# A decoder step on eight cores: weight panels loaded one by one, and prompt scores in three rounded passes

### What does this kernel compute?

```python
def cross_attend(h, k, v, w_q, w_o):
    Bn, L, _ = h.shape
    q = (h @ w_q).reshape(Bn, L, N_XHEADS, XHEAD_DIM)          # 4 heads of 256
    s = jnp.einsum('blhd,bmhd->bhlm', q, k).astype(jnp.float32) * (XHEAD_DIM ** -0.5)
    p = jax.nn.softmax(s, axis=-1).astype(v.dtype)
    o = jnp.einsum('bhlm,bmhd->blhd', p, v).reshape(Bn, L, D_MODEL)
    return o @ w_o

# in run_trunk, for the layer; D_MODEL 1024, D_FF 4096, N_MEM 256
x = x + mixer_block(rmsnorm(x, norm_mix_g), ...)   # w_in, four branches, gates, w_mix_out
x = x + cross_attend(rmsnorm(x, norm_x_g), mem_k, mem_v, w_xq, w_xo)
x = x + jnp.square(jax.nn.relu(rmsnorm(x, norm_ffn_g) @ w_ff1)) @ w_ff2
```

### What does the change do?

Each weight panel from the fifth on is loaded by itself, and its load waits only for the panel that stood in the same half of the home. The keys are copied in float32r by ScalarE in two halves, behind value panels 0 and 1 (k_hi); VectorE subtracts the rest in two halves, within the branch products (k_lo). Each query tile is copied in float32r by ScalarE (q_hi), and VectorE subtracts the rest (q_lo), which is what now marks the query unit's bank as free. The scores are q_hi x k_hi + q_hi x k_lo + q_lo x k_hi. The new key tile lies over staging tiles of the branches, so its first write waits for states_packed.

```diff
@@ -167,7 +167,7 @@
     x_d = dram_in("x", [2, P, KT // 2, TX])
     first_d = dram_in("first", [2, 4, P, KT // 2 * P])
     mem_d = dram_in("mem", [P, KT, N_MEM])
-    weights_d = dram_in("weights", [N_PAIRS - 2, P, 2 * KT * P])
+    weights_d = dram_in("weights", [N_PAIRS - 2, 2, P, KT * P])
     cols_d, mats_d = dram_in("cols", [P, N_COLS]), dram_in("mats", [P, N_MATS])
     kc_d, vc_d = dram_in("k_cache", [P, KT, N_MEM]), dram_in("v_cache", [P, MT, D_MODEL])
     gain_d = dram_in("norm_f", [P, D_MODEL])
@@ -234,21 +234,30 @@
     gates = wide[:, :].rearrange("p (i t) -> p i t", t=T)
     probs = wide[:, 2048:3072].rearrange("p (h m) -> p h m", h=HEADS)
     probs_t = wide[:, 3072:4096].rearrange("p (i t) -> p i t", t=P)
-    a_ext, b_ext, d_ext = sb("a_ext", [P, CT, EXT_A]), sb("b_ext", [P, CT, EXT_B]), sb("d_ext", [P, CT, EXT_D])
-    sig = sb("sig", [P, 2, TX])
+    stage_cols = (CT * EXT_A, CT * EXT_B, CT * EXT_D, 2 * TX, CT * T, 2 * (TX - B_COL), CT * T, CT * LEN_D)
+    stage_bytes = [-(-4 * n // 32) * 32 for n in stage_cols]
+    stage_at = place["mem_pair"] - sum(stage_bytes)
+
+    def staged(i, n):
+
+        return nc.alloc_sbuf_tensor_at(f"staged{i}", [P, n, stage_cols[i] // n], F32,
+                                       offset=stage_at + sum(stage_bytes[:i]))
+
+    a_ext, b_ext, d_ext, sig = staged(0, CT), staged(1, CT), staged(2, CT), staged(3, 2)
+    pooled, bh, bb, conv = staged(4, CT), staged(5, 2), staged(6, CT), staged(7, CT)
+
+    keys_pair = nc.alloc_sbuf_tensor_at("keys_pair", [P, 2, KT, N_MEM], F32R, offset=stage_at)
+    q_hi = nc.alloc_sbuf_tensor_at("q_hi", [P, KT, TOK], F32R, offset=place["gated"])
+    q_lo = nc.alloc_sbuf_tensor_at("q_lo", [P, KT, TOK], F32R, offset=place["merged"])
     win = sb("win", [P, 2, EXT_A])
-    pooled = sb("pooled", [P, CT, T])
-    bh, bb = sb("bh", [P, 2, TX - B_COL]), sb("bb", [P, CT, T])
     b_tmp = sb("b_tmp", [P, 3, LEN_B])
     states = b_tmp[:, :, :].rearrange("p i t -> p (i t)")[:, 0:STATES]
     keys_own = win[:, :, :].rearrange("p i t -> p (i t)")[:, 0:KT * OWN_MEM].rearrange("p (k t) -> p k t", k=KT)
-    conv = sb("conv", [P, CT, LEN_D])
     dn = sb("dn", [P, CT, T])
     cv, cu = sb("cv", [P, CT, T]), sb("cu", [P, CT, T])
     ln_sq = sb("ln_sq", [P, CT, T])
     v_tok, vs_tok = sb("v_tok", [P, CT, P]), sb("vs_tok", [CT * DEC_L, P])
     v_short = sb("v_short", [P, CT * DEC_L])
-    q = gated[:, :, :, :].rearrange("p s b t -> p (s b) t")
     q_s = sb("q_s", [P, KT, 32])
     soft = sb("soft", [P, 4, HEADS + 1])
     probs_s = sb("probs_s", [P, N_MEM])
@@ -275,7 +284,7 @@
     inv_count = mat("inv_count", CT * LEN_A).rearrange("p (g c) -> p g c", g=CT)
 
     first_in = [sem(f"first_in{j}") for j in range(3)]
-    home_in = [sem(f"home_in{i}") for i in range(HOMES)]
+    home_in = [[sem(f"home_in{i}_{j}") for j in range(2)] for i in range(HOMES)]
     x_in, x_in2, mem_got, cols_in, mats_in, mats_in2 = sem("x_in_sem"), sem("x_in2"), sem("mem_got"), sem("cols_in"), sem("mats_in"), sem("mats_in2")
     gains_in = sem("gains_in")
     kc_in, vc_in, outs = sem("kc_in"), sem("vc_in"), sem("outs")
@@ -301,6 +310,7 @@
         "conv_ready", "d_sum", "d_xc", "d_sqd", "d_var", "d_std", "dn_ready", "d_out"))
     merged_ready = sem("merged_ready")
     x1_sq, x1_sum, x1_std, h2_ready = sem("x1_sq"), sem("x1_sum"), sem("x1_std"), sem("h2_ready")
+    k_hi, k_lo, q_rounded = sem("k_hi"), sem("k_lo"), sem("q_rounded")
     scored, max_ready, exp_ready, p_ready, p_turned, pt_ready = (sem(n) for n in (
         "scored", "max_ready", "exp_ready", "p_ready", "p_turned", "pt_ready"))
     ss_max, ss_exp, ss_ready = sem("ss_max"), sem("ss_exp"), sem("ss_ready")
@@ -337,8 +347,10 @@
         return home(at // 2)[:, (at % 2) * KT * P:(at % 2 + 1) * KT * P]
 
     def has_come(panel):
-        i = PANEL_OF[panel] // 2
-        return home_in[HOME_OF[i]], 16 * TURN_OF[i]
+        i, j = divmod(PANEL_OF[panel], 2)
+        if i < 2:
+            return home_in[i][0], 16
+        return home_in[HOME_OF[i]][j], 16 * (TURN_OF[i] - (HOME_OF[i] < 2 and j == 1))
 
     def memory_weights(j):
 
@@ -367,11 +379,10 @@
 
         @block.sync
         def _(sp):
-            def home_is_free(i):
+            def home_is_free(i, j):
 
                 if BEFORE[i] is not None:
-                    for j in range(2):
-                        sp.wait_ge(*has_left(2 * BEFORE[i] + j))
+                    sp.wait_ge(*has_left(2 * BEFORE[i] + j))
                 if i < F1_PAIR or BEFORE[i] is not None and BEFORE[i] >= F1_PAIR:
                     return
                 if HOME_OF[i] == HOME_KEYS:
@@ -388,8 +399,10 @@
                     sp.wait_ge(*is_done(("v", KT - 1)))
 
             def pair(i):
-                home_is_free(i)
-                sp.dma_start(home(i), weights_d[i - 2]).then_inc(home_in[HOME_OF[i]], 16)
+                for j in range(2):
+                    home_is_free(i, j)
+                    part = slice(j * KT * P, (j + 1) * KT * P)
+                    sp.dma_start(home(i)[:, part], weights_d[i - 2, j]).then_inc(home_in[HOME_OF[i]][j], 16)
 
             half = KT // 2
 
@@ -406,8 +419,8 @@
             first(0, [1], first_in[1])
             first(0, [2, 3], first_in[2])
             sp.dma_start(x[:, half:, :], x_d[1]).then_inc(x_in2, 16)
-            first(1, [0, 1], home_in[0])
-            first(1, [2, 3], home_in[1])
+            first(1, [0, 1], home_in[0][0])
+            first(1, [2, 3], home_in[1][0])
             for i in range(2, N_PAIRS):
                 pair(i)
                 if i == 4:
@@ -648,12 +661,16 @@
 
             pe.wait_ge(x1_std, 1)
             pe.wait_ge(d_std, 1)
+            pe.wait_ge(k_lo, 2)
             for hd in range(HEADS):
                 for j in range(2):
                     pe.wait_ge(*is_out(("q", 2 * hd + j)))
                 out = PS[:, BANKS + hd // 2, (hd % 2) * N_MEM:(hd % 2 + 1) * N_MEM]
                 for j in range(2):
-                    ins = mm(out, q[:, 2 * hd + j, 0:TOK], keys[:, 2 * hd + j, :], start=j == 0, stop=j == 1)
+                    k = 2 * hd + j
+                    mm(out, q_hi[:, k, :], keys_pair[:, 0, k, :], start=j == 0, stop=False)
+                    mm(out, q_hi[:, k, :], keys_pair[:, 1, k, :], start=False, stop=False)
+                    ins = mm(out, q_lo[:, k, :], keys_pair[:, 0, k, :], start=False, stop=j == 1)
             ins.then_inc(scored, 1)
             free(("ss", 0))
             pe.wait_ge(kc_in, 16)
@@ -870,6 +887,11 @@
 
             for m in range(V_EARLY):
                 panel_hi("v", m)
+            act.wait_ge(states_packed, 1)
+            act.wait_ge(*is_out(("k", KT - 1)))
+            for j in range(2):
+                part = slice(j * half, (j + 1) * half)
+                f(keys_pair[:, 0, part, :], keys[:, part, :], ACT.Copy).then_inc(k_hi, 1)
             f(soft[:, 0, 0:1], eps[:, :], ACT.Sqrt)
             for m in range(KT):
                 square(("mix", m), x1, m, x1_sq)
@@ -879,7 +901,7 @@
             for m in range(KT):
                 act.wait_ge(*is_done(("q", m)))
                 f(q_s[:, m, 0:DEC_L], bank(("q", m))[:, TOK:T], ACT.Copy)
-                f(q[:, m, :], bank(("q", m))[:, 0:T], ACT.Copy).then_inc(out_sem(("q", m)), 1)
+                f(q_hi[:, m, :], bank(("q", m))[:, 0:TOK], ACT.Copy).then_inc(q_rounded, 1)
                 if m in (4, 5):
                     panel_hi("v", m - 2)
             panel_hi("v", 4)
@@ -1128,6 +1150,11 @@
                     dve.wait_ge(merged_ready, m - 1)
                 v.tensor_tensor(gated[:, m % 2, b, :], bank(("p", i))[:, 0:T], gates[:, b * KT + m, :],
                                 ALU.mult).then_inc(out_sem(("p", i)), 1)
+                if (m, b) in ((3, 3), (4, 3)):
+                    part = slice((m - 3) * half, (m - 2) * half)
+                    dve.wait_ge(k_hi, m - 2)
+                    v.tensor_tensor(keys_pair[:, 1, part, :], keys[:, part, :], keys_pair[:, 0, part, :].bitcast(F32),
+                                    ALU.subtract).then_inc(k_lo, 1)
                 if (m, b) in ((KT - 2, BRANCHES - 1), (KT - 1, 1)):
                     panel_lo("v", m - (KT - 2))
 
@@ -1159,6 +1186,11 @@
             for m in range(V_EARLY, V_EARLY + 2):
                 panel_lo("v", m)
 
+
+            for m in range(KT):
+                dve.wait_ge(q_rounded, m + 1)
+                v.tensor_tensor(q_lo[:, m, :], bank(("q", m))[:, 0:TOK], q_hi[:, m, :].bitcast(F32),
+                                ALU.subtract).then_inc(out_sem(("q", m)), 1)
 
             dve.wait_ge(scored, 1)
             scores = PS[:, BANKS:BANKS + 2, :].rearrange("p b (h m) -> p (b h) m", h=2)
@@ -1383,6 +1415,8 @@
     arr = np.asarray
     weights = all_panels(*(arr(w)[0] for w in (w_in, w_branch, w_mix_out, w_xq, w_xk, w_xv, w_xo, w_ff1, w_ff2)))
 
+    apart = np.ascontiguousarray(weights[2:].reshape(-1, P, 2, KT * P).transpose(0, 2, 1, 3))
+
     def columns(a):
 
```

(2 more changed lines are left out.)

### What does the profiler show before the change?

The page is one execution under the profiler, slowest core; times in us unless marked ns, Lnnn a source line. Parts: engine busy times, 40 slices in busy tenths (PEclk is TensorE's granted clock), DMA queues, the critical chain, the costliest instruction groups (busy, mean ns, idle before and its releaser), DMA issues.

```text
span 392.9 us, 8590 instructions; the slowest of 8 cores (392.2 to 392.9 us)
## 1 busy us (share of the span) xinstructions
PE 383.2 (98%) x3107; PEld 373.9 (95%) x3107; DVE 152.8 (39%) x367; ACT 90.2 (23%) x211; POOL 62.6 (16%) x131
## 2 busy tenths in 40 slices
PE   6999999999999999999999999999999999999994
PEld 6999999999999988999999978999999999999993
DVE  1452998619926376334423265133111110000102
ACT  2131103343354472002111461211111112000002
POOL 0004784012000000133320000022222220000000
PEclk9999999999999999999999999999999999999998
DMA  7999999999998499699997999089999999950001
GB/s 192 336 326 333 342 339 334 330 333 347 339 340 290 128 282 334 216 269 282 304 311 228 270 309 319 4 237 284 317 344 334 344 339 341 340 191 2 0 2 57
DMA packets 16311, 103.80 MB, mean 264 GB/s; under 512 B 2032, under 2 KB 2544, under 8 KB 4368
## 3 DMA queue, kind: packets, MB, share of 16 engines
q1 hardware_dynamic: 15840, 103.00, 81.0%
q10 hardware_dynamic: 432, 0.27, 0.2%
HBM read 102.23 MB, written 1.03 MB: 263 GB/s over the span
## 4 chain that ended last, share of the span: by engine, by line
PE 95%; DMA 2%; SPq 1%; issue 0%; ACT 0%; DVE 0%; POOLq 0%; DVEq 0%; ACTq 0%
PE ps L463 55%; PE ps L745 15%; PE ps L618 8%; PE ps L594 4%; PE ps L578 4%; DMA ring<-first 2%; PE ps L579 2%; PE ps L595 2%; PE ps L490 1%; PE ps L630 1%; PE ps L706 1%; PE ps L656 1%; PE ps L468 1%; SPq L401 0%; PE ps L733 0%
## 5 line engine op out<-in xcount | busy, mean ns | idle before, releaser
L463 PE MATMUL ps<-h,ring 128*128 128x136 f32 (+2 forms) x640 | 76.8, 280 | 0.0
L463 PEld LDWEIGHTS ps<-h,ring 128*128 128x128 f32 x640 | 75.8, 189 | 0.1
L463 PE MATMUL ps<-h,extra 128*128 128x136 f32 (+1 forms) x384 | 45.6, 278 | 0.0
L463 PEld LDWEIGHTS ps<-h,extra 128*128 128x128 f32 x384 | 45.1, 189 | 0.0
L1017 DVE SCALAR_TENSOR_TENSOR conv<-d_ext,cols_s,conv 128x166 f32<-128x166 f32 x120 | 43.6, 438 | 0.0
L745 PE MATMUL ps<-big,ring 128*128 128x136 f32 x320 | 37.7, 279 | 0.0
L745 PEld LDWEIGHTS ps<-big,ring 128*128 128x128 f32 x320 | 37.4, 190 | 0.0
L463 PE MATMUL ps<-x_in,extra 128*128 128x136 f32 x256 | 30.1, 278 | 0.0
L463 PE MATMUL ps<-x_in,ring 128*128 128x136 f32 x256 | 30.0, 278 | 0.0
L463 PEld LDWEIGHTS ps<-x_in,extra 128*128 128x128 f32 x256 | 29.9, 189 | 0.0
L618 PE MATMUL ps<-branch,ring 128*128 128x136 f32 x256 | 29.8, 279 | 0.0
(11 more groups left out here) (204 smaller groups left out, 444.1 us busy)
## 6 DMA issues: line engine op xcount, KB each, us to landing
ring<-weights SPq DMA_DIRECT2D x64, 1024.0 KB, 12.5
extra<-weights SPq DMA_DIRECT2D x26, 1024.0 KB, 18.3
ring<-first SPq DMA_DIRECT2D x3, 512.0 KB, 9.3
big<-mem SPq DMA_DIRECT2D x1, 1024.0 KB, 23.7
k_cache_s<-k_cache SPq DMA_DIRECT2D x1, 1024.0 KB, 9.5
v_cache_s<-v_cache SPq DMA_DIRECT2D x1, 1024.0 KB, 11.9
x_in<-x SPq DMA_DIRECT2D x2, 332.0 KB, 5.5
mats_s<-mats SPq DMA_DIRECT2D x1, 608.0 KB, 24.1
```

The source lines that it names most:

```text
L463: ins = mm(bank((n, i))[:, 0:width], w[:, k, :], rhs(k), start=k == 0, stop=k == KT - 1)
```

### How long did it take before?

| What | Value |
|---|---|
| time, median of 3 runs | 394.37 us (394.08 to 394.69) |
| the profiled execution's own time | 394.48 us |
| its span on the slowest core | 392.9 us |
| TensorE matmul busy | 383.2 us (98%) |
| VectorE, ScalarE, GpSimd busy | 152.8, 90.2, 62.6 us |
| granted TensorE clock, all cores | 0.995 to 0.999 |
| HBM read | 102.23 MB, 263 GB/s over the span |
| TensorE idle time ended by a load | 2.4 us in 3 waits, all on the first panels |

### What happened to the run time?

The kernel now needs 1.3% more time.

The changed kernel is slower. Its three undisturbed executions took 398.9 to 400.45 us, where the kernel before takes 394.48 us (394.08 to 394.76): a ratio of 1.013, 95% interval 1.0116 to 1.0145, or some 5.1 us. In some executions, of this kernel as of the kernel before, one die or both ran at a lower clock and the time was some 25 us longer or more; they are left out of every time and ratio here, and the others are called undisturbed. The time lies above the predicted range.

What follows compares the result with a forecast made beforehand. The prediction took TensorE, busy for 98% of the span, to bound the kernel. It summed 394.4 + 3.1 (wait at query unit 6) - 0.8 (shorter scores) = 396.7 us, with a range of 395.4 to 398.4.

Steps and rivals of the forecast that it cites:

- The new wait: At query unit 6, TensorE stands still for about 3.1 us until VectorE's first subtraction frees a bank.
- The clock: After the idle stretch at query unit 6, a falling granted clock could add 1 to 2 us; left outside the sum.
- The keys' rounding: Among the branch products, VectorE waits for ScalarE's rounded keys; landing a few microseconds earlier, they cause no stall.
- The scores: 16 float32 passes of 3.61 us become 24 rounded passes of about 2.8 us: a gain of 0.8 us.
- The single loads: Loads of one panel win nothing on TensorE's chain of waits, but land the first value panels before 176.23 us.
- The strongest way to the other side: At query unit 6, earlier subtractions leave TensorE unheld; only the 0.8 us gain remains, 393.6 us; chance of faster 0.06.

### Why was the prediction wrong: the clock after the wait was left out of the sum?

The prediction was 396.7 us, with a range of 395.4 to 398.4. The change makes the kernel 1.3% slower (399.6 us by the ratio, before 394.5). **The main cause is a wait of TensorE that VectorE's order of work creates, and the half clock behind it.** A query unit's bank is freed by VectorE's subtraction, and all these subtractions stand behind the low parts of value panels 2 and 3. TensorE therefore stands still for 3.06 us ahead of query unit 6, and units 6 and 7 then run partly at half clock. With only VectorE's order changed, so that each subtraction follows its query tile, the kernel takes 394.5 us, a ratio of 1.0013 (0.999 to 1.0037) to the kernel before. Nothing else was changed, so this order is shown to cost about 4.6 of the 5.1 us (the difference of the two ratios, times 394.5 us).

Point by point:

- **The new wait: right, in place and in size.** The prediction followed the chain from query unit 5 over ScalarE's rounding of value panel 3 and VectorE's low part to the first subtraction, and put the wait at about 3.1 us. It is 3.06 us on all eight cores, and query unit 6 starts 3.2 us later than it would have.
- **The clock: this step failed.** The prediction named a clock that falls after the idle stretch only as a way upward, together with a late rounding of the keys, for 1 to 2 us, and left both out of the sum; the range ended 1.7 us above the sum. On six of eight cores the granted clock fell to half (1.2 GHz) behind the wait. The two units that need 3.7 us took 6.70 us on core 7, a loss of 3.0 us. On five cores the piece of instructions was some 1.7 us longer, and on two cores there was no loss. The metric is the slowest core, so the core that loses most counts. On core 7, from start to start and against the same core of the kernel before, the query stage begins 0.8 us later behind the branch products, unit 6 is held for 3.2 us, the half clock adds 3.0 us, and the scores are 0.54 us shorter: 6.5 us, where its span is 6.3 us longer (398.8 against 392.5 us). With the wait kept and the fall of the clock taken away, the kernel took 398.0 us, inside the range.
- **That the idle time makes the clock fall is shown.** With 14 unused matmuls in the place of the wait, the last two units took 3.94 or 3.95 us on all eight cores of the profiled execution, at a granted clock of 0.997 or more in the mean of each core, and the kernel took 398.0 us. Over all undisturbed executions, the clock of a core was 0.993 or less on 14 of 24 cores in the changed kernel, on 1 of 32 with the unused matmuls, and on 4 of 120 in the kernel before. The Trainium skill ("TensorE: Matmul & The Clock Gate", section "What's actually happening") says that the array's clock is gated by how busy TensorE has been recently and that the gate's timing runs free of the kernel, so that the point of a transition varies. The trace agrees: equal waits of 3.06 us were followed by losses of 0, about 1.7 and 3.0 us on different cores.
- **The keys' rounding: wrong, but small.** The prediction expected no wait among the branch products, since single loads would bring the value panels a few microseconds earlier. With the loads alone changed, the first panel came 2.5 us earlier in the mean of the cores and the second 1.0 us. ScalarE rounds the keys behind both, VectorE waited 3.0 to 4.2 us for it, and TensorE ran out of banks for 0.5 to 0.7 us on four cores. With the keys' subtraction four products later, beside the better query order, no core waits there and the time falls from 394.5 to 393.85 us.
- **The scores: right in direction, half again too large.** The gain was put at 0.8 us, 3.61 us less 24 passes of 0.12 us. They take 3.00 us instead of 3.54 us from their first start to the next piece's, so the gain is 0.54 us. The 24 starts do lie 0.12 us apart; about 0.2 us are lost at the two ends, by a longer first pass and a gap behind the last, and the 3.61 us was a duration, 0.07 us longer than the distance of the starts. With both waits mended the kernel takes 393.85 us, 0.5 us under the kernel before (0.1 to 0.9 us by the interval), so the runs show no other cost of the passes.
- **The single loads: right.** Alone they gave 394.3 us, a ratio of 0.9994 (0.9977 to 1.0012). The trace of the changed kernel has 29,272 packets instead of 16,311 and 260 instead of 264 GB/s, and TensorE waits for no load beyond the first panels. They are of use only beside the three passes: with the three passes and loads in pairs, TensorE waited 1.3 to 2.6 us among the branch products on all cores.

The strongest way to the other side, in which the subtractions get their turn earlier and the time is 393.6 us, is not what the changed kernel does. It is what the kernel with both of VectorE's orders mended does, and that took 393.85 us.

### What carries over to other kernels?

When the instruction that frees a PSUM bank moves to another engine, read that engine's program order up to it: here two unrelated subtractions stood in front, one of them waiting for a third engine, and six banks were spent. A wait of TensorE of about 3 us (here from 2.4 us on) is to be priced with a second term for the clock that falls behind it, and on several cores with the worst case, since the slowest core sets the time: here the same wait cost 0, 1.7 or 3.0 us more. A gain of 0.5 us is easily buried by such a wait, so the order of the helpers deserves as much care as the passes that are saved.

### What did the runs show of the hardware?

- An idle time of 3.06 us was enough to halve TensorE's clock on six of eight cores; on the remaining two it stayed at 1.00. Idle times of 1.1 us at the start (eight matmul instructions of 166 columns took 1.30 us ahead of it and 1.37 us behind it) and of 0.5 to 0.7 us among the branch products (80 instructions in 9.50 us behind them) had no such effect.
- With the three passes and loads in pairs, idle times of 2.41 and 2.63 us were followed by the half clock, at a cost of 1.7 us each, while 2.28 and 2.39 us on two other cores, and 1.3 to 1.6 us on the remaining four, were not. The 3.06 us wait followed there as well; the piece behind it was then 3.95 us on one core, 5.3 to 5.6 us on four and 6.8 to 6.9 us on three.
- Halving the size of the loads from 1 MB to 0.5 MB, with 4 KB instead of 8 KB in a row of each partition, cost no time in a kernel that asks for some 260 GB/s.
